# A mixture-of-experts decoder layer: who makes the low half of every weight chunk

## Chip, cores and metric

The kernel runs on one core of one Trainium2 chip. The metric is the device time of one execution in microseconds. Engines are named as the profile names them: PE is TensorE (matmul), PEld its weight load, DVE is VectorE, ACT is ScalarE, POOL is GpSimd, SP is the engine that issues most DMAs.

## The reference, cut to what matters

One decoder layer over 512 tokens of width 1024, all in float32: an input projection, an attention branch with 8 heads, a gated linear recurrence, their merge and output projection, then a mixture of 16 experts, then a small gated embedding and a last norm. The part in which most time goes is the mixture: a token is sent to its best group of four experts and there to the best two, and

```python
for e in range(N_EXPERTS):                      # 16 experts, 1024 x 512, 1024 x 512, 512 x 1024
    he = jax.nn.silu(ht @ w_gate[e]) * (ht @ w_up[e])
    y = y + combine[:, e:e + 1] * (he @ w_down[e])
```

## The kernel before, in words

**Weights come in chunks.** Every weight matrix is read from memory in chunks of 1 MB, 128 partitions x 2048 float32 columns; there are 127 of them. SP loads chunk c into a slot of a ring (`raw`, four slots at first and six from the expert stage on). TensorE multiplies in the type fp32r, which keeps fewer bits than float32, so each operand is split in two: a high half, which is the value cast to fp32r, and a low half, which is the value minus its high half. A product is then three matmuls, hi x hi, hi x lo and lo x hi (`mm3`, lines 1593 to 1595).

**Three engines split a chunk.** ACT writes the high half `whi` in one instruction of 2048 columns (`hi_part`, line 878). Then DVE subtracts columns 0 to 1535 (`lo_part`, line 1176) and POOL columns 1536 to 2047 (`lo_part`, line 737) into `wlo`. `whi` and `wlo` have three slots each, so the high half of chunk c waits until PE has used chunk c-3 (semaphore `w_used`). PE's `chunk` waits for `hi_ready` and for both parts of the low half, `lo_dve` and `lo_pool`; SP's `load` waits for both too before it overwrites a raw slot (lines 657 to 659).

**The order is written out by hand, engine by engine.** Each engine has its own list of instructions and runs it in order. In the first third (`JOBS`) the lists walk over the same jobs: projections, recurrence, attention heads. `job_splits` puts each chunk's split three chunks ahead of the job that uses it.

**The expert stage.** One expert takes one step and six chunks: two of w_up (U), two of the next expert's w_gate (G), two of w_down (D). In chunk numbers with c = `step_base(par)`: U is c and c+1, G is c+2 and c+3, D is c+4 and c+5. PE's order in a step is: 8 transposes of the next expert's token rows X (line 1793), U (24 matmuls), first half of G (12), 4 transposes of `he` (line 1827), second half of G (12), D (24). ACT's order is: sil, XT_hi (2), hi(c+2), hi(c+3), hi(c+4), heT_hi, hi(c+5), hi(c+6), hi(c+7), first half of Y. DVE's order (`dve_step`) is: XT_lo (2, line 1474), lo(c+2), lo(c+3), he (line 1491), lo(c+4), heT_lo (line 1496), lo(c+5), lo(c+6), lo(c+7), second half of Y (line 1507). POOL's order (`pool_step`) is: the copy of an index list (line 807), lo(c+2), the gather of the rows X of the expert after next (an indirect DMA issued by POOL, line 814), lo(c+3) to lo(c+7). SP's order is: write Y of an earlier expert (line 706, after DVE's Y), then the six loads (line 663), each after the low half of the chunk six before. 14 of the 16 steps stand in a hardware loop of two steps each on POOL and PE; the last two are written out, and their POOL part gathers nothing. ACT, DVE and SP have the first two steps written out as well.

**Around it.** POOL also makes some constants, the reciprocal roots of the norms (line 744), a few products of the recurrence (lines 771 to 776) and of the merge (line 781), and after the last expert the eight gathers of expert outputs (line 857), which stand behind its `lo_part(C_TAIL + 2)`.

Of the kernel before, what the change touches and what calls it, by code (L numbers as in the profile page):

```python
# [19 lines left out]
ALU = mybir.AluOpType  # L20
ACT = mybir.ActivationFunctionType
F32 = mybir.dt.float32
# [11 lines left out]
MORE_SLOTS = 6  # L34
SPLIT_SLOTS = 3
CH = 2048
DVE_COLS = 1536


class Banks:  # L40
# [15 lines left out]
def trunk(nc, x, p, norm_mix, w_in, conv_w, conv_b, w_rg_a, b_rg_a, w_rg_x, b_rg_x, rg_lambda,  # L56
# [4 lines left out]
    T = S // P  # L61
# [59 lines left out]
    def step_base(e):  # L121

        return C_MOE + 2 + PER_E * e
# [154 lines left out]
    with ExitStack() as ctx:  # L278
        def sem(name):
            return ctx.enter_context(nc.semaphore(name))  # L280
# [198 lines left out]
        free = [sem(f"bank{b}_free") for b in range(8)]  # L479
        raw_in = [sem(f"raw{s}_in") for s in range(MORE_SLOTS)]  # L480
        hi_ready = sem("hi_ready")
        lo_dve = sem("lo_dve_ready")
        lo_pool = sem("lo_pool_ready")
        w_used = sem("w_used")
        x_in = [sem(f"x_in{i}") for i in range(T)]
        params_in = sem("params_in")
# [102 lines left out]
        def wait_read(eng, key, it=0):  # L589

            b, r, _, _ = banks.at[key]
            eng.wait_ge(free[b], r + 1 + it * per_free[b])
# [9 lines left out]
        def job_splits(job, done, split):  # L602

            kind = job[0]
            if kind in ("xr", "xg"):
                c = chunk_of[kind, job[1] // 2]
            elif kind in ("q", "k", "v"):
                c = chunk_of[kind, job[1]]
            elif kind == "g":
                n = job[1] // 2  # L610
                c = chunk_of["ga", n] if n < 4 else chunk_of["gr", n - 4]
            elif kind == "yr":
                c = chunk_of["ro", job[1] // 4]
            else:
                return done
            while done < c + 3:
                split(done)
                done += 1
            return done
# [27 lines left out]
        def _(sp):  # L647
# [4 lines left out]
            def load(c, it, src):  # L652

                s = raw_slot[c]
                if raw_nth[c] > 1 or not isinstance(it, int) or it > 0:

                    last = c - (RAW_SLOTS if c < C_MORE else MORE_SLOTS)
                    sp.wait_ge(lo_dve, last + 1 + PER_IT * it)
                    sp.wait_ge(lo_pool, last + 1 + PER_IT * it)
                elif c >= C_MORE:  # L660
                    sp.wait_ge(w_used, C_MOE)
                dst = raw[s][:].rearrange("p (k n) -> p k n", k=src.shape[1])
                sp.dma_start(dst, src).then_inc(raw_in[s], 16)
# [67 lines left out]
        def _(pool):  # L731
            step = chained(pool, pool_chain)

            def lo_part(c, it=0):

                pool.wait_ge(hi_ready, c + 1 + PER_IT * it)
                pool.tensor_tensor(wlo[c % SPLIT_SLOTS][:, DVE_COLS:], raw[raw_slot[c]][:, DVE_COLS:],  # L737
                                   whi[c % SPLIT_SLOTS][:, DVE_COLS:].bitcast(F32),
                                   ALU.subtract).then_inc(lo_pool, 1)

            def root_of_ms(norm, i):

                pool.wait_ge(ms_done, T * norm + i + 1)
# [13 lines left out]
            pool.iota(token_id[:], pattern=[[P, T]], base=0, channel_multiplier=1).then_inc(consts_made, 1)  # L757
            for i in range(T):
                root_of_ms(0, i)
            lo_part(0)  # L760
            lo_part(1)


            done = 2
            for job in JOBS:
                done = job_splits(job, done, lo_part)
                if job[0] == "rg":
                    for m in (2 * job[1], 2 * job[1] + 1):

                        pool.wait_ge(ge_sq, m + 1)  # L770
                        step(pool.tensor_scalar(ge[m % 2][:], ge[m % 2][:], 0.044715, 1.0, ALU.mult, ALU.add))
                        pool.tensor_tensor(ge[m % 2][:], ge[m % 2][:], xgs[m % 2][:], ALU.mult).then_inc(ge_in, 1)
                    for m in (2 * job[1], 2 * job[1] + 1):
                        wait_read(pool, ("rgx", m))
                        pool.wait_ge(xc_ready, m + 1)
                        pool.tensor_tensor(ig[m % 2][:], ig[m % 2][:], xc[m % 2][:], ALU.mult).then_inc(ig_ready, 1)

            pool.wait_ge(gates_in[1], 16)
            for m in range(KD):
                wait_read(pool, ("yr", m))  # L780
                pool.tensor_tensor(gate_r[:, m, :], yr[:, m, :], gate_r[:, m, :], ALU.mult).then_inc(gated, 1)
            for c in range(done, chunk_of["wo", 0, 0] + 3):
                lo_part(c)

            pool.wait_ge(merged_ready, KD)
            pool.iota(iota_i[:], pattern=[[1, P]], base=0, channel_multiplier=0).then_inc(route_made, 1)
            for c in range(chunk_of["wo", 0, 0] + 3, C_MOE + 2):
                lo_part(c)
            for i in range(T):
                root_of_ms(1, i)  # L790
            lo_part(C_MOE + 2)
            wait_read(pool, "lists")
            pool.wait_ge(h2_out, 16 * T)

# [3 lines left out]
                                        bass.IndirectOffsetOnAxis(idx_now[par][:].bitcast(U32), 0))\  # L798
                    .then_inc(X_in[par], 16)

            def pool_step(par, it, e, last=False, more=True):
                c = step_base(par)
                if more:

                    wait_read(pool, "lists")
                    wait_full(pool, ("XT2", "first") if par == 0 else ("XT2", 0), it=it)
                    pool.tensor_copy(idx_now[par][:], token_of[:, bass.ds(e * 4 + 8, 1)]).then_inc(index_ready, 1)


                    pool.wait_ge(index_ready, it * 2 + par + 1)  # L810
                lo_part(c + 2, it)
                if more:
                    pool.wait_ge(h2_out, 16 * T)
                    pool.indirect_dma_start(X[par][:], None, h2_d,  # L814
                                            bass.IndirectOffsetOnAxis(idx_now[par][:].bitcast(U32), 0))\
                        .then_inc(X_in[par], 16)
                for j in range(3, 6 if last else 8):
                    lo_part(c + j, it)

            lo_part(C_MOE + 3)  # L820
            with pool.Fori(0, NE // 2 - 1) as it:
                pool_step(0, it, it * 2)
                pool_step(1, it, it * 2 + 1)
            pool_step(0, NE // 2 - 1, NE - 2, more=False)
            pool_step(1, NE // 2 - 1, NE - 1, last=True, more=False)
            lo_part(C_TAIL + 2)

            def over_pool(e, j, n):
                pool.tensor_copy(idx_now[0][:], token_of[:, bass.ds(e * 4 + j, 1)]).then_inc(over_index, 1)
# [25 lines left out]
            for i in range(T):  # L855
                for k in range(2):
                    pool.indirect_dma_start(yg[i][k][:], None, y_d,
                                            bass.IndirectOffsetOnAxis(slot_i[:, k, i:i + 1].bitcast(U32), 0))\
                        .then_inc(yg_in[i], 16)
            lo_part(C_TAIL + 3)  # L860
            for i in range(T):
                root_of_ms(2, i)
            lo_part(C_TAIL + 4)
            for i in range(T):
                root_of_ms(3, i)

# [303 lines left out]
        def _(dve):  # L1170
            step = chained(dve, dve_chain)

            def lo_part(c, it=0):

                dve.wait_ge(hi_ready, c + 1 + PER_IT * it)
                dve.tensor_tensor(wlo[c % SPLIT_SLOTS][:, 0:DVE_COLS], raw[raw_slot[c]][:, 0:DVE_COLS],  # L1176
                                  whi[c % SPLIT_SLOTS][:, 0:DVE_COLS].bitcast(F32),
                                  ALU.subtract).then_inc(lo_dve, 1)

            def mean_sq(norm, i):  # L1180
                dve.wait_ge(ss_done, T * norm + i + 1)
# [408 lines left out]
        def _(pe):  # L1590
# [6 lines left out]
            def chunk(c, k, it=0):  # L1597

                s = c % SPLIT_SLOTS
                n = c + 1 + PER_IT * it  # L1600
                pe.wait_ge(hi_ready, n)
                pe.wait_ge(lo_dve, n)
                pe.wait_ge(lo_pool, n)
                return [t[s][:].rearrange("p (k n) -> p k n", k=k) for t in (whi, wlo)]

            def used(ins):
# [364 lines left out]
```

## Time and profile before

| | us |
|---|---|
| time, median of the runs | 829.04 |
| time, lowest of the runs | 825.51 |
| span of the profiled execution, first to last instruction | 826.0 |
| of it the expert steps, 434.4 to 729.9 | 295.5 |

The profile's times are from the start of the span. The profiled execution's own time is not listed apart from its span; the lowest run is 0.5 us below the span and the median 3.0 us above it, so what lies around the span is small. In the timeline a row gives start, duration, engine, line, operation, written tile <- read tiles, sizes, count, and in brackets the idle time before and what ended it. The duration of a row that merges two instructions (x2) is that from the start of the first to the end of the last.

### The profile page before, as it was taken

Reading aid. Unit: us, or ns where it says so; the run is one execution under the profiler, and the core shown is the slowest. Engines: PE = TensorE matmul, PEld = TensorE weight load, DVE = VectorE, ACT = ScalarE, POOL = GpSimd, SP = SyncE. Lnnn points to the kernel's source line nnn. Section 1 sums busy time; section 2 is a strip of 40 time slices with the busy share of each in tenths; the row PEclk is TensorE's granted clock in tenths of the full one; section 3 lists DMA queues with packets and bytes.
Section 4 is the critical chain, followed back from the end, with each engine's and each line's share of the span. In section 5 each row is a group of like instructions: output and inputs, shape, how many; then the busy total and the mean of one; then the engine's idle time right before and its main releaser. Section 6 shows DMA issues by size and latency. Waiting matters only on the chain.

```text
span 826.0 us, 9955 instructions
## 1 busy us (share of the span) xinstructions
PE 749.9 (91%) x3403; PEld 604.0 (73%) x3403; DVE 552.5 (67%) x600; ACT 418.8 (51%) x447; POOL 339.8 (41%) x215
## 2 busy tenths in 40 slices
PE   4999999999999999999459999999999999988994
PEld 3877977788877878887147777777777777766783
DVE  5859474553355513954648999899999999864635
ACT  6383633442333423113317777777677667754623
POOL 3250500002110017112116777677777777786211
PEclk9999989999889999999859999999999999988998
DMA  8731322223122265321927999999999999967102
GB/s 249 227 103 51 127 70 98 89 77 102 52 77 76 77 203 206 102 102 28 412 95 246 364 375 362 371 372 369 371 369 382 369 377 371 384 252 267 65 1 102
DMA packets 55880, 173.30 MB, mean 210 GB/s; under 512 B 6792, under 2 KB 25768, under 8 KB 43432
## 3 DMA queue, kind: packets, MB, share of 16 engines
q1 hardware_dynamic: 46040, 146.13, 47.3%
q10 hardware_dynamic: 6352, 14.16, 4.8%
q0 software_dynamic: 3456, 12.58, 4.3%
q8 instruction: 20, 0.33, 0.2%
q14 instruction: 12, 0.10, 0.0%
HBM read 156.08 MB, written 16.78 MB: 209 GB/s over the span
## 4 chain that ended last, share of the span: by engine, by line
PE 61%; DVE 15%; issue 11%; ACT 7%; DMA 3%; POOL 2%; SPq 0%; DVEq 0%; ACTq 0%; POOLq 0%
PE bank L1593 18%; PE bank L1595 17%; PE bank L1594 17%; ACT whi L878 4%; DVE wlo L1176 4%; PE bank L1793 2%; PE bank L1694 1%; DVE heT_lo L1496 1%; DVE xc L1251 1%; DMA raw<-in_w_in_dram 1%; PE bank L1692 1%; DVE he L1491 1%; PE bank L1705 1%; PE bank L1691 1%; PE bank L1759 1%
## 5 line engine op out<-in xcount | busy, mean ns | idle before, releaser
L737 POOL TENSOR_TENSOR wlo<-raw,whi 128x512 fp32r<-128x512 f32 x127 | 257.0, 2031 | 387.4 <-ACT whi L878 387.0
L1176 DVE TENSOR_TENSOR wlo<-raw,whi 128x1536 fp32r<-128x1536 f32 x127 | 295.7, 2337 | 90.6 <-ACT whi L878 83.2
L878 ACT ACTIVATE whi<-raw 128x2048 fp32r<-128x2048 f32 x127 | 243.7, 1920 | 115.5 <-PE bank L1595 109.8
L1593 PE MATMUL bank<-whi,XT_hi 128*128 128x512 f32 x256 | 104.6, 408 | 8.8 <-POOL wlo L737 6.5
L1593 PE MATMUL bank<-hT_hi,whi 128*128 128x512 f32 x256 | 106.4, 416 | 4.2 <-POOL wlo L737 4.2
L1594 PE MATMUL bank<-hT_lo,whi 128*128 128x512 f32 x256 | 104.4, 408 | 0.0
L1595 PE MATMUL bank<-hT_hi,wlo 128*128 128x512 f32 x256 | 104.1, 407 | 0.0
L1595 PE MATMUL bank<-whi,XT_lo 128*128 128x512 f32 x256 | 100.8, 394 | 0.0
L1594 PE MATMUL bank<-wlo,XT_hi 128*128 128x512 f32 x256 | 100.4, 392 | 0.0
L1593 PEld LDWEIGHTS bank<-whi,XT_hi 128*128 128x128 f32 x256 | 48.5, 189 | 26.3 <-issue 15.8
L1593 PEld LDWEIGHTS bank<-hT_hi,whi 128*128 128x128 f32 x256 | 51.2, 200 | 16.3 <-issue 5.0
L1593 PE MATMUL bank<-whi,heT_hi 128*128 128x512 f32 x128 | 52.4, 410 | 10.8 <-DVE heT_lo L1496 10.7
L1595 PEld LDWEIGHTS bank<-hT_hi,wlo 128*128 128x128 f32 x256 | 50.9, 199 | 11.5
L1594 PEld LDWEIGHTS bank<-hT_lo,whi 128*128 128x128 f32 x256 | 50.9, 199 | 10.4
L1595 PEld LDWEIGHTS bank<-whi,XT_lo 128*128 128x128 f32 x256 | 48.3, 189 | 10.8
L1594 PEld LDWEIGHTS bank<-wlo,XT_hi 128*128 128x128 f32 x256 | 48.6, 190 | 8.9
L1595 PE MATMUL bank<-whi,heT_lo 128*128 128x512 f32 x128 | 51.1, 399 | 0.0
L1594 PE MATMUL bank<-wlo,heT_hi 128*128 128x512 f32 x128 | 50.9, 397 | 0.0
L1325 DVE TENSOR_TENSOR wT_lo<-bank,wT_hi 128x512 fp32r<-128x512 f32 (+1 forms) x24 | 13.0, 596 | 50.5 <-ACT wT_hi L1000 50.5
L972 ACT ACTIVATE stage<-bank 128x512 f32<-128x512 f32 x16 | 9.6, 598 | 72.5 <-PE bank L1595 72.5
L1593 PEld LDWEIGHTS bank<-whi,heT_hi 128*128 128x128 f32 x128 | 24.7, 193 | 21.6 <-issue 15.2
L814 POOL DMA_INDIRECT X<-h_scratch,idx_now x14 | 32.5, 2319 | 2.2 <-issue 1.9
(257 smaller groups left out, 1256.1 us busy)
## 6 DMA issues: line engine op xcount, KB each, us to landing
raw<-in_w_exp_gate_dram SPq DMA_DIRECT2D x32, 1024.0 KB, 7.2
raw<-in_w_exp_up_dram SPq DMA_DIRECT2D x32, 1024.0 KB, 7.3
raw<-in_w_exp_down_dram SPq DMA_DIRECT2D x32, 1024.0 KB, 6.9
raw<-in_w_in_dram SPq DMA_DIRECT2D x18, 1024.0 KB, 5.5
expert_out_scratch<-Y SPq DMA_DIRECT2D x16, 512.0 KB, 3.0
gates_scratch<-stage ACTq DMA_DIRECT2D x16, 256.0 KB, 2.4
raw<-in_w_out_dram SPq DMA_DIRECT2D x4, 1024.0 KB, 5.3
raw<-in_w_ple_gate_dram SPq DMA_DIRECT2D x4, 1024.0 KB, 11.3
```

Source lines behind the costliest of these rows:

```text
L737: pool.tensor_tensor(wlo[c % SPLIT_SLOTS][:, DVE_COLS:], raw[raw_slot[c]][:, DVE_COLS:], whi[c % SPLIT_SLOTS][:, DVE_COLS:].bitcast(F32), ...
L814: pool.indirect_dma_start(X[par][:], None, h2_d, bass.IndirectOffsetOnAxis(idx_now[par][:].bitcast(U32), 0))\
L878: act.activation(whi[c % SPLIT_SLOTS][:], raw[raw_slot[c]][:], copy).then_inc(hi_ready, 1)
L972: act.activation(stage[s][:], b[:], ACT.Sigmoid).then_inc(free_of(job), 1)
L1176: dve.tensor_tensor(wlo[c % SPLIT_SLOTS][:, 0:DVE_COLS], raw[raw_slot[c]][:, 0:DVE_COLS], whi[c % SPLIT_SLOTS][:, 0:DVE_COLS].bitcast(F32) ...
L1251: step(dve.scalar_tensor_tensor(out=xc[s][:], in0=xrp[s][:, j:j + S], scalar=taps[j], in1=xc[s][:], op0=ALU.mult, op1=ALU.add))
L1325: dve.tensor_tensor(wT_lo[:, cols], wb[:, 0:FILL[b]], wT_hi[:, cols].bitcast(F32), ALU.subtract).then_inc(free_of(("wT", h, b)), 1)
L1491: dve.tensor_tensor(he[:], b[:], sil[:], ALU.mult).then_inc(free_of(("U", par)), 1)
L1593: pe.matmul(dst, lhs[0], rhs[0], start=first, stop=False)
L1594: pe.matmul(dst, lhs[0], rhs[1], start=False, stop=False)
L1595: return pe.matmul(dst, lhs[1], rhs[0], start=False, stop=last)
L1793: ins = pe.transpose(b[:, P * k:P * k + P], X[par][:, 4 * a + k::KD], ident[:])
```

## The change

The column split is gone. DVE's `lo_part` subtracts all 2048 columns in one instruction and signals the one semaphore `lo_ready`; SP and PE wait for that alone. DVE's list keeps its order. POOL's list loses all 127 subtractions. What is left of `pool_step` is the index copy and the gather directly behind it; its first 14 steps are written out in Python instead of a hardware loop, with constant indices, and the last two steps, which gathered nothing, are empty.

```diff
@@ SP @@
-                    sp.wait_ge(lo_dve, last + 1 + PER_IT * it)
-                    sp.wait_ge(lo_pool, last + 1 + PER_IT * it)
+                    sp.wait_ge(lo_ready, last + 1 + PER_IT * it)
@@ POOL @@
-            def lo_part(c, it=0):
-
-                pool.wait_ge(hi_ready, c + 1 + PER_IT * it)
-                pool.tensor_tensor(wlo[c % SPLIT_SLOTS][:, DVE_COLS:], raw[raw_slot[c]][:, DVE_COLS:],
-                                   whi[c % SPLIT_SLOTS][:, DVE_COLS:].bitcast(F32),
-                                   ALU.subtract).then_inc(lo_pool, 1)
...
-            def pool_step(par, it, e, last=False, more=True):
-                c = step_base(par)
-                if more:
-
-                    wait_read(pool, "lists")
-                    wait_full(pool, ("XT2", "first") if par == 0 else ("XT2", 0), it=it)
-                    pool.tensor_copy(idx_now[par][:], token_of[:, bass.ds(e * 4 + 8, 1)]).then_inc(index_ready, 1)
-
-
-                    pool.wait_ge(index_ready, it * 2 + par + 1)
-                lo_part(c + 2, it)
-                if more:
-                    pool.wait_ge(h2_out, 16 * T)
-                    pool.indirect_dma_start(X[par][:], None, h2_d,
-                                            bass.IndirectOffsetOnAxis(idx_now[par][:].bitcast(U32), 0))\
-                        .then_inc(X_in[par], 16)
-                for j in range(3, 6 if last else 8):
-                    lo_part(c + j, it)
-
-            lo_part(C_MOE + 3)
-            with pool.Fori(0, NE // 2 - 1) as it:
+            def pool_step(par, it, e):
+
+                wait_read(pool, "lists")
+                wait_full(pool, ("XT2", "first") if par == 0 else ("XT2", 0), it=it)
+                pool.tensor_copy(idx_now[par][:], token_of[:, 4 * e + 8:4 * e + 9]).then_inc(index_ready, 1)
+
+
+                pool.wait_ge(index_ready, it * 2 + par + 1)
+                pool.wait_ge(h2_out, 16 * T)
+                pool.indirect_dma_start(X[par][:], None, h2_d,
+                                        bass.IndirectOffsetOnAxis(idx_now[par][:].bitcast(U32), 0))\
+                    .then_inc(X_in[par], 16)
+
+            for it in range(NE // 2 - 1):
                 pool_step(0, it, it * 2)
                 pool_step(1, it, it * 2 + 1)
-            pool_step(0, NE // 2 - 1, NE - 2, more=False)
-            pool_step(1, NE // 2 - 1, NE - 1, last=True, more=False)
-            lo_part(C_TAIL + 2)
@@ DVE @@
-                dve.tensor_tensor(wlo[c % SPLIT_SLOTS][:, 0:DVE_COLS], raw[raw_slot[c]][:, 0:DVE_COLS],
-                                  whi[c % SPLIT_SLOTS][:, 0:DVE_COLS].bitcast(F32),
-                                  ALU.subtract).then_inc(lo_dve, 1)
+                dve.tensor_tensor(wlo[c % SPLIT_SLOTS][:], raw[raw_slot[c]][:],
+                                  whi[c % SPLIT_SLOTS][:].bitcast(F32), ALU.subtract).then_inc(lo_ready, 1)
@@ PE @@
                 pe.wait_ge(hi_ready, n)
-                pe.wait_ge(lo_dve, n)
-                pe.wait_ge(lo_pool, n)
+                pe.wait_ge(lo_ready, n)
```

## Rows read from the trace of the kernel before

**Rows 1.** The page: busy time, share of the span and instructions of each engine.

```profile
PE 749.9 (91%) x3403; PEld 604.0 (73%) x3403; DVE 552.5 (67%) x600; ACT 418.8 (51%) x447; POOL 339.8 (41%) x215
```

**Rows 2.** Windows: length, busy PE, PEld, DVE, ACT, POOL, granted clock, DMA share, GB/s.

```profile
20.00:110.00 90.00, 85.94 (x417) 71.42 (x416) 63.47 (x94) 48.29 (x61) 29.14 (x20) 0.99 0.39 125
...
400.00:405.00 5.00, 2.61 (x10) 0.62 (x7) 1.43 (x9) 2.02 (x3) 1.19 (x1) 1.00 1.02 426
...
592.20:612.10 19.90, 18.58 (x86) 14.84 (x85) 18.35 (x12) 14.04 (x12) 13.94 (x9) 1.00 0.97 380
...
710.30:729.90 19.60, 19.38 (x90) 15.54 (x89) 16.53 (x12) 15.14 (x14) 17.69 (x7) 1.00 0.71 279
```

**Rows 3.** Timeline of PE in the expert stage.

```profile
454.65 1.04 PE L1793 MATMUL bank<-ident,X 128*128 128x128 f32 x8
...
582.14 0.63 PE L1827 MATMUL bank<-ident,he 128*128 128x128 f32 x4
...
583.09 0.47 PE L1593 MATMUL bank<-whi,XT_hi 128*128 128x512 f32 x1 [0.32 <-POOL wlo L737]
...
586.66 0.47 PE L1593 MATMUL bank<-whi,heT_hi 128*128 128x512 f32 x1 [0.56 <-DVE heT_lo L1496]
...
592.23 1.04 PE L1793 MATMUL bank<-ident,X 128*128 128x128 f32 x8
593.03 0.48 PE L1593 MATMUL bank<-whi,XT_hi 128*128 128x512 f32 x1
...
710.31 1.04 PE L1793 MATMUL bank<-ident,X 128*128 128x128 f32 x8
```

**Rows 4.** Timeline of DVE in one expert step.

```profile
576.26 1.76 DVE L1176 TENSOR_TENSOR wlo<-raw,whi 128x1536 fp32r<-128x1536 f32 x1 [0.58 <-ACT whi L878]
578.49 2.30 DVE L1176 TENSOR_TENSOR wlo<-raw,whi 128x1536 fp32r<-128x1536 f32 x1 [0.47 <-ACT whi L878]
...
581.31 4.51 DVE L1176 TENSOR_TENSOR wlo<-raw,whi 128x1536 fp32r<-128x1536 f32 x1
```

**Rows 5.** Timeline of POOL in the same step.

```profile
579.33 2.32 POOL L814 DMA_INDIRECT X<-h_scratch,idx_now  x1 [0.16 <-issue]
581.66 2.53 POOL L737 TENSOR_TENSOR wlo<-raw,whi 128x512 fp32r<-128x512 f32 x2
```

**Rows 6.** Waits from 455 to 730: total us, times, longest us.

```profile
ACT whi L878 <- PE bank L1595: 49.9, 56, 1.8
```

**Rows 7.** A w_up load: its issue, the high half that reads it, median landing.

```profile
594.77 1.09 SPq L663 DMA_DIRECT2D raw<-in_w_exp_up_dram  x2
...
605.89 1.92 ACT L878 ACTIVATE whi<-raw 128x2048 fp32r<-128x2048 f32 x1 [1.01 <-PE bank L1595]
...
raw<-in_w_exp_up_dram SPq DMA_DIRECT2D x2, 1024.0 KB, 6.9
```

**Rows 8.** DVE subtraction and multiplication: duration ns min/median/max, first and last start.

```profile
L1176 DVE TENSOR_TENSOR wlo<-raw,whi x127: 1743/2214/4518, 14.2 to 784.9; 128x1536 fp32r<-128x1536 f32 x127
...
L1265 DVE TENSOR_TENSOR th<-th,ig x4: 691/692/695, 59.5 to 107.1; 128x512 f32<-128x512 f32 x4
```

**Rows 9.** Timeline of DVE in the first stage.

```profile
27.54 1.27 DVE L1221 TENSOR_TENSOR lam<-lam 128x4 f32<-128x4 f32 x1
...
29.05 0.16 DVE L1221 TENSOR_TENSOR lam<-lam 128x4 f32<-128x4 f32 x1
```

**Rows 10.** Timelines of PE, ACT and POOL: end of D in two steps, and the tail.

```profile
591.75 0.60 ACT L1084 ACTIVATE Y<-bank 128x512 f32<-128x512 f32 x1
...
719.83 0.63 PE L1827 MATMUL bank<-ident,he 128*128 128x128 f32 x4
...
728.35 0.60 ACT L1084 ACTIVATE Y<-bank 128x512 f32<-128x512 f32 x1 [0.46 <-PE bank L1595]
...
746.20 5.77 POOL L737 TENSOR_TENSOR wlo<-raw,whi 128x512 fp32r<-128x512 f32 x2 [3.64 <-ACT whi L878]
752.12 0.96 POOL L857 DMA_INDIRECT yg<-expert_out_scratch,slot_i  x1
```

More of the change, by code:

```diff
@@ L36 @@
 CH = 2048
-DVE_COLS = 1536
 class Banks:
@@ L481, in trunk @@
         hi_ready = sem("hi_ready")
-        lo_dve = sem("lo_dve_ready")
-        lo_pool = sem("lo_pool_ready")
+        lo_ready = sem("lo_ready")
         w_used = sem("w_used")
@@ L759, in _ @@
                 root_of_ms(0, i)
-            lo_part(0)
-            lo_part(1)
-            done = 2
             for job in JOBS:
-                done = job_splits(job, done, lo_part)
                 if job[0] == "rg":
@@ L781, in _ @@
                 pool.tensor_tensor(gate_r[:, m, :], yr[:, m, :], gate_r[:, m, :], ALU.mult).then_inc(gated, 1)
-            for c in range(done, chunk_of["wo", 0, 0] + 3):
-                lo_part(c)
             pool.wait_ge(merged_ready, KD)
             pool.iota(iota_i[:], pattern=[[1, P]], base=0, channel_multiplier=0).then_inc(route_made, 1)
-            for c in range(chunk_of["wo", 0, 0] + 3, C_MOE + 2):
-                lo_part(c)
             for i in range(T):
                 root_of_ms(1, i)
-            lo_part(C_MOE + 2)
             wait_read(pool, "lists")
@@ L859, in _ @@
                         .then_inc(yg_in[i], 16)
-            lo_part(C_TAIL + 3)
             for i in range(T):
                 root_of_ms(2, i)
-            lo_part(C_TAIL + 4)
             for i in range(T):
```

## The prediction

> **What bounds the kernel now.** I read the page first: PE is busy for 91% of the span, DVE for 67%, POOL for 41% [rows 1]. So PE sets the time, and what can be won is its idle time. Then the windows, to see where that lies. From 20 to 110 us PE is busy 85.94 of 90 us; an expert step shows 18.58 of 19.90 us, at a granted clock of 1.00 and with the DMA engines busy 97% of the time [rows 2]. The page counts a matmul longer than it holds up the next, so I take the idle time from start times, in PE's timeline. Thirteen steps lie between the transposes at 454.65 and at 710.31: 255.66 / 13 = 19.67 us a step [rows 3]. There are 15 such steps; the sixteenth has no gate chunks.
>
> What would a step be if PE never waited? From 586.66 to 592.23 PE runs 24 matmuls in 5.57 us [rows 3]. About 0.08 of that is the restart, so one takes 0.229 us, and 72 take 16.5. The 8 transposes of X take 593.03 - 592.23 = 0.80, the 4 of `he` half of that, 0.4 [rows 3]. Together 17.7 us. So each step loses about 1.95 us, 29 us over 15 steps.
>
> Where does it lose them? PE's timeline names two ends of waits in this step: 0.32 us until POOL's low half (G, second chunk), and 0.56 us until `heT_lo` (D) [rows 3]; with the difference between the page's matmul length and the real spacing each is 0.2 to 0.3 us longer. A third, before the first chunk of G, shows in some steps only. Behind them stand DVE and POOL. DVE's subtraction of 1536 columns takes 1.76 us at 576.26, 2.30 at 578.49 and 4.51 at 581.31 [rows 4]. The last of these starts while POOL issues its gather (2.32 us) and then has two subtractions queued (2.53 us, to 584.19) [rows 5]. If DVE begins when they end, 584.19 + 1.76 = 585.95, which is its end within 0.13: it stands still until POOL is through. By these rows the two engines' subtractions exclude each other, and the split of the columns buys nothing. `heT_lo` is queued behind that long instruction, and PE's D behind `heT_lo`.
>
> There is a natural experiment. Step 15 gathers nothing. From the transposes of `he` to ACT's first half of Y it takes 728.35 - 719.83 = 8.52 us, where a normal step takes 591.75 - 582.14 = 9.61 [rows 3, 10]. With the gather gone, 1.09 us is back, though both engines still subtract.
>
> **The price of the new instruction.** The shortest of 1536 columns is 1.743 us; a 512-column operation with two SBUF inputs takes 0.692 [rows 8]. That is 1.03 ns a column, so 2048 columns take 1.743 + 0.53 = 2.27 us, 2.29 from the undisturbed 1.76 [rows 4]. Below that it can't go unless a column got cheaper; the upper bound is that none of the present stretching is POOL's, when 4 / 3 of the median 2.214 gives 2.95 us. I take 2.29, as step 15 and the arithmetic above both say that the stretching is POOL's.
>
> **One step walked through.** Time 0 is the start of U. PE alone: U to 5.5, first G chunk to 8.2, `he` transposes to 8.6, second G chunk to 11.4, D to 16.9, X transposes to 17.7. ACT finishes hi(c+2) at 2.8, hi(c+3) at 4.9. DVE: lo(c+2) 2.8 to 5.1, wanted at 5.4; lo(c+3) to 7.4, wanted at 8.5; `he` to 8.1, wanted at 8.1; lo(c+4) to 10.4, `heT_lo` to 11.1, wanted at 11.3; lo(c+5) 11.4 to 13.7, wanted at 14.0; lo(c+6) and lo(c+7) have over 1 us. All three waits go, but each is replaced by a margin of 0 to 0.3 us. DVE's own load is 6 x 2.29 and five operations of 0.68, 17.1 us, with handovers about 17.6. PE, DVE and their chain thus allow 17.7 to 18.0; I take 18.0.
>
> **What is late next: the transfers.** A step moves 380 GB/s x 19.9 us = 7.5 MB by this window, over others of the stage 0.96 of the time on average. Where nothing but transfers runs, the share reads 1.02 [rows 2]. So the DMA engines need 0.96 x 19.67 / 1.02 to 1.00 = 18.5 to 18.9 us a step, more than 18.0; I take 18.7. It doesn't bind at once. A w_up load is issued at 594.77, lands 6.9 us later, at 601.7, and its high half is cast at 605.89, so 4.2 us are in hand [rows 7]. The faster step takes some 1.6 of them, since Y's copy, which SP waits for ahead of this load, comes 0.4 us later and the cast 1.2 earlier; but the cast itself may slip about 1.5 before PE sees it. So some 4 us are left to spend, at 0.7 us a step: five or six steps run at 18.0, the other nine at 18.7. Step 15 loads less (share 0.71 [rows 2]) and already runs at about 18.5; it gains 0.6.
>
> Sum: 5 x 1.67 + 9 x 0.97 + 0.6 = 17.7 us. Bounds: all 15 steps at 17.8, 28 us; all at 18.9, 11 us. POOL's gather comes earlier in the step, beside Y's copy and XT_lo, and its rows are wanted only at 16.9; I cost it and the written-out loop at nothing.
>
> The Trainium skill speaks against any gain here: "DMA: Bandwidth & Descriptors" (its table at the top, HBM-per-NC limit) puts a core's share of memory bandwidth at about 358 GB/s, which by 7.5 MB a step would make the floor 20.9 us, above the present step. By that figure this trace could not read its 380 GB/s over a step and 426 where only transfers run [rows 2], so the measurement decides against the figure as a floor, and the rival on transfers below goes by rows.
>
> **Elsewhere.** In the first stage DVE is on the chain. Its 31 subtractions outside the expert steps grow by 0.53 us where POOL did not disturb them; but POOL's subtractions also held up others: a 128x4 operation takes 1.27 us at 27.54, where the next of its kind takes 0.16 [rows 9]. On the chain from 27 to 81 us I count two subtractions (+1.1) and four such hold-ups (-3.9). PE idles 4 us there [rows 2], so the gain is 0 to 3; I take 1. Attention leaves DVE idle half of the time: 0. In the tail, DVE's last subtraction ahead of Y is longer by 0.53 and `he` of the last expert later by 0.3; but the eight output gathers no longer wait behind POOL's two subtractions, which end at 751.97, directly before the first gather at 752.12, though Y's last rows landed before that [rows 10]: -0.7. Net 0, between -1 and +1.
>
> Total: 826.0 - 17.7 - 1 = 807.3 us of span, 18.7 less. Against the median of the runs, 3 us above the span, that is 810.3; I say 810.5.
>
> **Rivals.**
> (a) The transfers bind at once, as the 97% suggests: the stage gains the idle share only, 15 x 0.5 to 0.8 = 8 to 12 us, 817 to 821. For it: the share. Against: ACT's casts wait 49.9 us for PE and never for a load [rows 6], so slack must go first. If memory itself is the floor, nothing is won and the time is 826 to 829.
> (b) DVE takes POOL's place: `he` and `heT_lo`, queued behind instructions 0.5 us longer, are late in each step, since their margin is 0.0 to 0.2. Each could cost 0.3 to 0.5 a step: gain 5 to 10, 819 to 824.
> (c) Slower: the stretching isn't POOL's, and 2048 columns take 2.95 us. DVE's step is then 6 x 2.95 + 3.4 + 0.5 = 21.6 us, 1.9 above the present one: +29 us, 858. It decides from (19.67 - 3.9) / 6 = 2.63 us an instruction on. For it: the median of 2.21 and DVE's busy 18.35 of 19.90 us in a step [rows 2, 8]. Against: rows 4 and 5 and step 15.
> (d) No transfer limit at all: 17.8 us a step, 28 us, 800.
>
> **Chances.** Forecast, 804 to 815: 0.52. (a) 0.17, (b) 0.16, (d) 0.10, (c) 0.05. Faster by over 2% (about what a measurement of this kernel can tell from no change) means below 812.5, which cuts through the forecast: 0.42 of its 0.52 and all of (d) lie below, 0.53 in all. (a), (b) and the rest of the forecast are within 2%: 0.42. Slower: 0.05. The range 801 to 823 leaves out most of (c), half of (d) and the end of (b).
>
> **What the changed profile would show.** DVE's subtraction at 2.29 us with hardly any spread; POOL busy under 100 us; PE's steps at 18.0 at first and 18.7 later, with ACT's cast then waiting for a DMA, of w_up first; no wait of D for `heT_lo` over 0.2 us. I would be wrong if DVE's instruction were above 2.4 us, if PE's steps were above 19 with no waits for DMA (then (b)), or if the time went below 803.

## The result, and the profile after

The changed kernel takes 795.76 us (median of 4 runs, 795.24 to 798.31), the kernel before 828.46 beside it. The ratio is 0.962, 95% interval [0.959, 0.965]; one of the four runs of the kernel before took 1075.03 us and is left out of it, the other three took 825.51 to 829.04. The profiled execution took 796.13 us with a span of 794.4, so 31.6 us of span went (826.0 to 794.4), where 18.7 were forecast. The time lies below the range (801 to 823). The direction was right, the size was not.

The page of the changed kernel: busy time by engine, GB/s in 40 slices of the span, and the group of the new instruction (busy us, mean ns).

```profile
PE 736.0 (93%) x3403; PEld 603.9 (76%) x3403; DVE 531.8 (67%) x600; ACT 418.9 (53%) x447; POOL 71.1 (9%) x88
...
GB/s 255 240 107 53 112 50 144 58 103 67 107 66 81 93 79 318 86 153 0 223 285 146 299 420 410 414 421 416 415 404 413 417 417 410 381 277 266 15 1 106
...
L1144 DVE TENSOR_TENSOR wlo<-raw,whi 128x2048 fp32r<-128x2048 f32 x127 | 290.4, 2297 | 81.2 <-ACT whi L846 72.1
```

DVE does 512 columns more per chunk and is busy 21 us less than before [rows 1]; one instruction takes 2.297 us. The eleven slices from 457 to 675 us, in the expert steps, now move 404 to 421 GB/s.

PE's timeline of the changed kernel: the transposes that open expert steps, and those of `he`.

```profile
430.12 1.04 PE L1759 MATMUL bank<-ident,X 128*128 128x128 f32 x8
...
572.48 1.04 PE L1759 MATMUL bank<-ident,X 128*128 128x128 f32 x8
...
581.56 0.63 PE L1793 MATMUL bank<-ident,he 128*128 128x128 f32 x4
...
590.23 1.04 PE L1759 MATMUL bank<-ident,X 128*128 128x128 f32 x8
...
679.00 1.04 PE L1759 MATMUL bank<-ident,X 128*128 128x128 f32 x8
```

From 572.48 to 590.23 a step takes 17.75 us (five of them from 590.23 to 679.00 take 17.75 each), against 19.67 [rows 3]. No row of this step has a bracket: PE waits for nothing, and 17.75 is the 17.7 us that PE needs by itself. Late steps are as short as early ones, so nothing took over after a few.

DVE's timeline in the same step; in brackets the idle time before, and what ended it.

```profile
574.11 0.68 DVE L1474 COPY Y<-bank 128x512 f32<-128x512 f32 x1
574.71 1.28 DVE L1441 TENSOR_TENSOR XT_lo<-bank,XT_hi 128x512 fp32r<-128x512 f32 x2
576.17 4.50 DVE L1144 TENSOR_TENSOR wlo<-raw,whi 128x2048 fp32r<-128x2048 f32 x2 [0.18 <-ACT whi L846]
580.58 0.69 DVE L1458 TENSOR_TENSOR he<-bank,sil 128x512 f32<-128x512 f32 x1
581.18 2.28 DVE L1144 TENSOR_TENSOR wlo<-raw,whi 128x2048 fp32r<-128x2048 f32 x1
583.38 0.69 DVE L1463 TENSOR_TENSOR heT_lo<-bank,heT_hi 128x512 fp32r<-128x512 f32 x1
```

The subtraction between `he` and `heT_lo` takes 2.28 us; before it was 4.51 with a quarter fewer columns [rows 4]. POOL's timeline shows what is left there:

```profile
573.66 0.58 POOL L785 COPY idx_now<-token_of 128x1 int32<-128x1 int32 x1 [15.94 <-PE bank L1759]
574.51 0.97 POOL L790 DMA_INDIRECT X<-h_scratch,idx_now  x1 [0.27 <-POOL idx_now L785]
```

The issue of the gather takes 0.97 us instead of 2.32 [rows 5].

Waits of the changed kernel between 440 and 700 us: total, times, longest.

```profile
ACT whi L846 <- PE bank L1562: 32.4, 59, 0.8
...
DVE wlo L1144 <- ACT whi L846: 16.3, 36, 0.7
```

ACT still waits for PE (49.9 us before [rows 6], in another window) and never for a load.

**The ledger.** I line up the same work in both traces (us from the start of the span; before, after, difference so far):

| | before | after | so far |
|---|---|---|---|
| last matmul on the columns of the input projection starts (in the 290s) | 294.36 | 293.38 | -0.98 |
| first transposes of X | 423.94 | 419.08 | -4.9 |
| second step begins | 434.37 | 430.12 | -4.3 |
| end of the last D | 746.95 | 713.91 | -33.0 |
| span | 826.0 | 794.4 | -31.6 |

The expert stage gave 28.8 us, the stretch around 300 us gave 3.8 and what lies ahead of it 1.0. The tail took 1.4 back, and the start of the first expert 0.6: three more of its matmuls than before start 0.43 us apart, the spacing at the lower clock level, instead of 0.23. Of these the forecast had only the 1.0 at its size.

The 3.8 us: in the chain of the kernel before, PE's next block waits for a round trip through memory.

```profile
295.87 4.24 DMA gates_scratch<-stage
300.13 0.39 ACTq L1007
300.55 0.61 ACTq L1007
...
303.80 0.51 PE bank L1593
304.31 0.43 PE bank L1594
```

That write lands after 4.24 us. PE idles for 2.03 us, and its next matmuls start 0.43 us apart instead of 0.23: the granted clock from 303 to 307 us is 0.64, a part of the time at the lower of its two levels. The late landing makes 2.2 of the 3.8 us, these matmuls the rest. In the changed kernel the same write is issued at 294.89 and the read that waits for it at 296.93, 2.0 us later, and PE runs through. Does this follow from the change? `unrolled_only` has the long landing too (issued 295.84, read at 299.67); `gather_first` has not (295.83 and 297.85), though it keeps every POOL subtraction, and nor has `cols_1792`. In the eleven other kernels the read comes 2.0 us after the write. Each kernel has one profiled execution, so whether the long landing belongs to a kernel or to an execution is not shown, and what lengthens it stays open.

### The profile page after: what moved, and what is told of

It is laid out like the page before. It is cut to its first block, busy times and chain, and to the rows that moved or that the text cites. A ratio compares the mean times of both kernels' runs of the same rounds, so it can differ in the third digit from the quotient of the medians.

```text
span 794.4 us, 9525 instructions
## 1 busy us (share of the span) xinstructions
PE 736.0 (93%) x3403; PEld 603.9 (76%) x3403; DVE 531.8 (67%) x600; ACT 418.9 (53%) x447; POOL 71.1 (9%) x88
## 3 DMA queue, kind: packets, MB, share of 16 engines
q1 hardware_dynamic: 46040, 146.13, 47.9%
## 4 chain that ended last, share of the span: by engine, by line
PE 82%; DVE 8%; ACT 3%; DMA 3%; issue 3%; POOL 1%; SPq 0%; POOLq 0%; DVEq 0%; ACTq 0%
PE bank L1560 24%; PE bank L1562 24%; PE bank L1561 24%; PE bank L1759 2%; PE bank L1660 2%; DMA raw<-in_w_in_dram 1%; PE bank L1658 1%; PE bank L1671 1%; PE bank L1793 1%; ACT whi L846 1%; PE bank L1657 1%; PE bank L1725 1%; DMA yg<-expert_out_scratch,slot_i 1%; PE bank L1661 1%; DVE h L1331 1%
## 5 line engine op out<-in xcount | busy, mean ns | idle before, releaser
L1144 DVE TENSOR_TENSOR wlo<-raw,whi 128x2048 fp32r<-128x2048 f32 x127 | 290.4, 2297 | 81.2 <-ACT whi L846 72.1
L1560 PE MATMUL bank<-whi,heT_hi 128*128 128x512 f32 x128 | 50.7, 396 | 1.5 <-DVE heT_lo L1463 1.5
L766 POOL TENSOR_TENSOR gate_r<-yr,gate_r 128x512 f32<-128x512 f32 x8 | 11.5, 1453 | 219.0 <-DMA gate_r<-gates_scratch 215.2
L1273 DVE TENSOR_TENSOR_SCAN left<-rest,ones 128x512 f32<-128x512 f32 (+3 forms) x32 | 24.5, 812 | 9.3 <-ACT rest L960 9.3
```

The costliest lines, as they stand in the source:

```text
L1144: dve.tensor_tensor(wlo[c % SPLIT_SLOTS][:], raw[raw_slot[c]][:], whi[c % SPLIT_SLOTS][:].bitcast(F32), ALU.subtract).then_inc(lo_ready, 1)
L1273: dve.tensor_tensor_scan(left[:, left_at[i]:left_at[i] + w][:, ::-1], rest[:, z_at[i]:z_at[i] + w][:, ::-1], ones[:, 0:1].broadcast_to([P, ...
L1560: pe.matmul(dst, lhs[0], rhs[0], start=first, stop=False)
```

## The experiments

Three theories come back in several expectations; each names its other rivals itself. L (lock): DVE's subtraction and POOL's subtraction exclude each other, so the split bought nothing. O (order): they exclude each other, and what counts is who stands in line first, above all behind the gather, whose issue holds back three subtractions of POOL. D (transfers): the floor of a step by transfers is 18.5 to 18.9 us (D1, the forecast) or that of the bytes, about 17.4 (D2). Steps are means between transposes of X, from the second of them on (of the last eleven in `transfers_alone`). The medians are of four runs, of ten in `unrolled_only` and of two in `transfers_alone`.

| run | median us | ratio, 95% | step us |
|---|---|---|---|
| unrolled_only | 827.41 | 1.000 [0.998, 1.003] | 19.68 |
| gather_first | 809.19 | 0.980 [0.975, 0.985] | 18.54 |
| dve_two_parts | 797.11 | 0.964 [0.960, 0.968] | 17.78 |
| pool_unrelated_work | 842.41 | 1.019 [1.014, 1.023] | 20.95 |
| pool_memset | 795.54 | 0.961 [0.957, 0.965] | 17.75 |
| transfers_alone | 779.45 | 0.943 [0.937, 0.949] | 17.38 |
| cols_1792 | 834.02 | 1.010 [1.003, 1.017] | 20.47 |
| cols_1024 | 916.80 | 1.111 [1.105, 1.118] | 25.3 |
| cols_1792_gather_first | 798.33 | 0.965 [0.960, 0.970] | 17.94 |
| tail_order | 797.30 | 0.964 [0.959, 0.969] | 17.75 |
| tail_and_loads | 794.03 | 0.958 [0.954, 0.961] | 17.75 |

**unrolled_only** is the kernel before with POOL's loop written out.

```diff
-            with pool.Fori(0, NE // 2 - 1) as it:
+            for it in range(NE // 2 - 1):
...
```

> The kernel before with POOL's loop of expert steps written out with constant indices, and nothing else changed. Theory L (the two engines' subtractions exclude each other, and that is the whole gain): no change, 825 to 831, expert step 19.6 to 19.7 us. Theory U (the loop on POOL cost something that the change took away): a step falls by 0.3 us or more, time under 822. All theories that put the gain on the gather's place also expect no change here.

Ratio 1.000 [0.998, 1.003], on 10 runs: this part of the change is worth nothing that can be measured.

**gather_first** is the same with the gather ahead of `lo_part(c + 2)`. All 127 POOL subtractions stay.

```diff
-                lo_part(c + 2, it)
                 if more:
...
-                for j in range(3, 6 if last else 8):
+                for j in range(2, 6 if last else 8):
```

> As unrolled_only, and POOL issues the gather of X directly behind its index copy, ahead of its lo(c+2), as the changed kernel does; POOL still subtracts 512 columns of every chunk. Theory L: the gather no longer queues two subtractions behind it, but both engines still exclude each other; as in step 15 of the kernel before, which gathers nothing, a step loses about 1.1 us and is 18.5, time 826 - 16 = 810 to 814. Theory G (the gather's place is all of it): the step is 17.75 and the time 796 to 800. If neither matters: 826 to 830.

18.2 us less than `unrolled_only`: over half of the gain, for two edited lines. In the profiled executions 16.1 us of it lie in 14 expert steps, and 2.2 ahead of them, where `unrolled_only` has the long landing. POOL's timeline in it, and then DVE's:

```profile
564.18 0.98 POOL L813 DMA_INDIRECT X<-h_scratch,idx_now  x1 [0.27 <-POOL idx_now L807]
565.19 8.08 POOL L737 TENSOR_TENSOR wlo<-raw,whi 128x512 fp32r<-128x512 f32 x3
```

```profile
569.25 0.68 DVE L1490 TENSOR_TENSOR he<-bank,sil 128x512 f32<-128x512 f32 x1
569.85 2.25 DVE L1175 TENSOR_TENSOR wlo<-raw,whi 128x1536 fp32r<-128x1536 f32 x1
572.03 0.68 DVE L1495 TENSOR_TENSOR heT_lo<-bank,heT_hi 128x512 fp32r<-128x512 f32 x1
```

The gather now falls beside Y's copy and XT_lo and takes 0.98 us, and DVE's 4.51 us instruction is 2.25. The two engines still stand in each other's way, but now POOL pays: its subtractions take 2606 ns in the mean (2031 before), DVE's 2025 (2337 before). That is the better bargain, though not because POOL is idle, since it stands open for 47.9 of the 50 us from 500 to 550: `he` and `heT_lo` no longer queue behind a long instruction of DVE. What the step still lacks to 17.75 us lies with POOL, whose subtraction holds 27.5% of the chain that ended last from 500 to 690 us.

**dve_two_parts** is the changed kernel with DVE's instruction cut at column 1536; POOL does none.

```diff
-                dve.tensor_tensor(wlo[c % SPLIT_SLOTS][:], raw[raw_slot[c]][:],
+                dve.tensor_tensor(wlo[c % SPLIT_SLOTS][:, 0:1536], raw[raw_slot[c]][:, 0:1536],
...
+                dve.tensor_tensor(wlo[c % SPLIT_SLOTS][:, 1536:], raw[raw_slot[c]][:, 1536:],
```

> The changed kernel with DVE's subtraction cut in two instructions on DVE, 1536 and 512 columns, both by DVE. Each pair costs 1.76 + 0.69 less 0.07 of overlap, 2.38 us in place of 2.29. Theory L: it is who does the columns that matters and not the number of instructions; DVE's load of a step is 17.1 + 0.5 = 17.6 us, the margin of `he` (0.0 to 0.1 us) is gone, so PE loses 0 to 0.3 us a step: 796 to 801. If the single long instruction were the gain, the time would go back towards 828.

The parts take 1763 and 710 ns, 0.18 us more than one instruction, and the time is that of the changed kernel within its interval. That it is one instruction matters little; that POOL does none of it takes 12.1 us off `gather_first`.

**pool_unrelated_work** gives the changed kernel six POOL subtractions a step (14 steps) that read and write tiles which nobody waits for.

```diff
+                for j in range(2, 8):
+                    pool.wait_ge(hi_ready, step_base(par) + j + 1 + PER_IT * it)
+                    step(pool.tensor_tensor(over_lo[:, 0:HALF], x2[:, 0, 0:HALF], x2[:, 1, 0:HALF], ALU.subtract))
```

> The changed kernel, with POOL doing six subtractions of 128x512 a step in the first 14 expert steps that read other data in SBUF, write to a scratch tile and are waited for by nobody; each starts when a high half is ready, as the old ones did. Theory L: DVE's subtraction is held up though it depends on nothing of POOL. The two kinds share one path, 6 x (2.29 + 1.28) = 21.4 us a step, so a step is 21 to 23 us, DVE's mean subtraction 2.9 us or more, and the time 840 to 870, slower than the kernel before. Rival W (PE merely waited for POOL's late part, the engines don't disturb each other): no change, 796 to 798, step 17.75.

46.6 us more than the changed kernel, 15 more than the kernel before beside it (827.75). Nothing waits for these subtractions, and from 440 to 700 us PE never waits for X. DVE's timeline, then POOL's:

```profile
564.18 0.68 DVE L1461 TENSOR_TENSOR he<-bank,sil 128x512 f32<-128x512 f32 x1
564.78 3.82 DVE L1147 TENSOR_TENSOR wlo<-raw,whi 128x2048 fp32r<-128x2048 f32 x1
568.52 0.68 DVE L1466 TENSOR_TENSOR heT_lo<-bank,heT_hi 128x512 fp32r<-128x512 f32 x1
569.12 9.34 DVE L1147 TENSOR_TENSOR wlo<-raw,whi 128x2048 fp32r<-128x2048 f32 x3
...
578.99 1.27 DVE L1444 TENSOR_TENSOR XT_lo<-bank,XT_hi 128x512 fp32r<-128x512 f32 x2
```

```profile
562.36 2.75 POOL L790 DMA_INDIRECT X<-h_scratch,idx_now  x1 [0.27 <-POOL idx_now L785]
565.13 15.86 POOL L795 TENSOR_TENSOR over_lo<-x 128x512 fp32r<-128x512 f32 x6
```

POOL's six take 15.86 us, 2.64 each (1.30 us when it goes first, 3.2 when it waits out one of DVE's); DVE's subtractions of this step take 2.28 to 3.82 us, and their mean over the run is 2814 ns against 2297.

**pool_memset** is the same with an instruction that writes as much and reads nothing.

```diff
-                    step(pool.tensor_tensor(over_lo[:, 0:HALF], x2[:, 0, 0:HALF], x2[:, 1, 0:HALF], ALU.subtract))
+                    step(pool.memset(over_raw[:, 0:HALF], 0.0))
```

> pool_unrelated_work with a memset of 128x512 in SBUF (a write with no input read) in place of each of POOL's six subtractions of a step. If any SBUF access of POOL excludes DVE's subtraction, a step is over 18.5 us and the time over 808. If only reading does, DVE's subtraction stays at 2.29 us and the time at 796 to 799.

795.54 us: no effect. DVE's subtraction and the memset on the page of this run:

```profile
L1147 DVE TENSOR_TENSOR wlo<-raw,whi 128x2048 fp32r<-128x2048 f32 x127 | 291.0, 2302 | 79.0 <-ACT whi L849 70.7
...
L795 POOL MEMSET over_raw<- 128x512 f32 x84 | 44.2, 527 | 172.9 <-ACT whi L849 172.9
```

In its timeline a memset starts at 569.69, inside a DVE subtraction that runs from 569.60 to 571.89, and both have their usual length. So it isn't POOL's waits or its writes that hold DVE. What the subtraction has and the memset lacks is the reading of SBUF. A memset (0.53 us) is also shorter than a subtraction (1.30), but DVE's mean of 2302 ns shows no stretching at all. And not every DVE instruction is held: in `pool_unrelated_work` XT_lo, which reads one input from PSUM, takes its usual 1.27 us at 578.99, in the middle of POOL's six subtractions. The Trainium skill has this as a rule ("SBUF — State Buffer", SBUF: two separate sides): the port pair that the two engines share is an exclusive lock, which whoever starts first keeps for the whole instruction, and a DVE operation with two SBUF inputs meets it only against a GpSimd operation that reads SBUF. The two runs agree with the second half of it, 2814 ns against 2302. That the one in line waits out whole instructions shows most plainly in `cols_1024` below, where the order of the profile's start times does not decide who goes first.

**transfers_alone** keeps every load, cast and gather of the changed kernel. It leaves out the low products of the experts (hi x hi alone, 24 matmuls a step) and three quarters of DVE's subtraction there.

```diff
-                        ins = mm3(b[:], [t[par][:, kk, :] for t in (XT_hi, XT_lo)], [t[:, k, :] for t in w],
-                                  kk == 0, kk == KD - 1)
+                        ins = pe.matmul(b[:], XT_hi[par][:, kk, :], w[0][:, k, :], start=kk == 0, stop=kk == KD - 1)
...
```

> The changed kernel with the work of the expert steps cut down and all transfers kept: PE multiplies only high half by high half (24 matmuls a step in place of 72), DVE subtracts 512 columns of each expert chunk in place of 2048. It measures what a step costs the DMA engines. Theory D1 (the forecast's arithmetic: busy share of the step divided by the share where only transfers run): a step stays at 18.5 to 18.9 us, which the changed kernel's 17.75 already speaks against. Theory D2 (bytes at the best rate seen, 7.34 MB at 426 GB/s): 17.2 to 17.5 us, so the changed kernel is 0.3 to 0.5 us from its next bound. Theory D3 (the transfers are far from a bound): ACT's list, 6 x 1.92 and five of 0.6, ends the step at 15 to 16.5.

A step takes 17.38 us in the mean of the last eleven. The first three take only 13.99, 14.09 and 16.02: the loads in hand when the steps begin are worth 8.0 us. The window from 550 to 600 us (columns as in [rows 2]), then its waits from 440 to 700:

```profile
550.00:600.00 50.00, 33.49 (x105) 22.34 (x104) 20.63 (x32) 39.64 (x33) 3.69 (x6) 0.70 1.01 422
```

```profile
ACT whi L846 <- DMA raw<-in_w_exp_up_dram: 31.4, 28, 1.8
...
ACT whi L846 <- DMA raw<-in_w_exp_down_dram: 13.5, 13, 1.3
```

Only now does ACT wait for loads, at 422 GB/s: this is the floor, and D2 holds. The bytes of a step are 7.34 MB (six chunks of 1.049, 0.52 of Y, 0.52 of X); 7.34 MB / 422 GB/s = 17.4 us.

**cols_1792** and **cols_1024** are the kernel before with one number changed.

```diff
-DVE_COLS = 1536
+DVE_COLS = 1792
```

> The kernel before with the split at 1792 columns: DVE does 1792 (2.03 us), POOL 256 (about 0.7 us). Theory L: the pair takes 2.7 us of the shared path in place of 3.05, and the queue behind the gather is shorter by 1.2 us, so a step is 18.4 to 19.0 us and the time 808 to 818. Theory P (the engines work side by side and PE waits for the later of two): DVE's part is longer by 0.27 us, so no gain, 826 to 832.

> The kernel before with the split at 1024 columns: DVE 1024 (1.22 us), POOL 1024 (2.5 us). Theory L: 3.7 us of the shared path a chunk, 22.3 a step, and the gather; a step of 21.5 to 24 us, 855 to 895. Theory P: POOL's 6 x 2.5 us and the gather are 17.4 us a step beside DVE's 11, so PE is nearly free: 815 to 832.

The first came out with the wrong sign: less work on POOL, more time. The second went the right way and further than expected. DVE's timeline of `cols_1024`, then POOL's, show the lock at its plainest:

```profile
576.87 8.49 DVE L1176 TENSOR_TENSOR wlo<-raw,whi 128x1024 fp32r<-128x1024 f32 x1
```

```profile
577.23 7.05 POOL L737 TENSOR_TENSOR wlo<-raw,whi 128x1024 fp32r<-128x1024 f32 x3
```

An instruction of 1.23 us alone is open for 8.49 and ends 1.08 us after POOL's three do. It opened 0.36 us before the first of them, while POOL issued its gather, and still came behind all three, which follow each other without a pause: a start in the profile doesn't mean that the engine runs.

Why further than expected? Two steps of `cols_1024` by windows (columns as in [rows 2]), and PE's timeline:

```profile
541.96:568.23 26.27, 20.93 (x85) 16.57 (x84) 20.25 (x12) 13.96 (x12) 18.56 (x9) 0.87 0.78 279
593.23:617.13 23.90, 18.52 (x85) 14.80 (x84) 20.24 (x12) 13.96 (x12) 18.55 (x9) 1.00 0.81 293
```

```profile
661.55 0.77 PE L1593 MATMUL bank<-whi,heT_hi 128*128 128x512 f32 x1 [3.69 <-DVE heT_lo L1496]
662.11 0.63 PE L1594 MATMUL bank<-wlo,heT_hi 128*128 128x512 f32 x1
```

PE waits 3.69 us for `heT_lo` behind that instruction, and then runs at the lower of its two clock levels, 0.43 us a matmul. The two steps at a granted clock of 1.00 take 23.9 and 23.5 us, inside the 21.5 to 24 that were expected; the other twelve, at 0.87 to 0.93, take 25.0 to 26.4. So the waits are as L has them, and the rest is the clock.

POOL's timeline of `cols_1792`, then PE's:

```profile
559.65 2.59 POOL L814 DMA_INDIRECT X<-h_scratch,idx_now  x1 [0.15 <-issue]
562.25 5.93 POOL L737 TENSOR_TENSOR wlo<-raw,whi 128x256 fp32r<-128x256 f32 x3
```

```profile
564.96 0.47 PE L1593 MATMUL bank<-whi,XT_hi 128*128 128x512 f32 x1 [1.86 <-POOL wlo L737]
```

I had priced POOL's part by its columns. But an instruction of 256 columns takes 2146 ns in the mean, as long as one of 512 (2031), because most of it is standing behind a DVE instruction, and that one is longer now. Behind the gather three such stand, and PE waits 1.86 us for one. Here too a part is the clock: five of the 14 steps run at a granted clock of 0.92 and take 21.5 to 22.1 us, the nine at 1.00 take 20.0. That is still 0.3 us above the kernel before, so the sign stands, but more than half of the step's excess is PE's clock after its longer waits.

**cols_1792_gather_first** joins this split to `gather_first`: if the order is what turned the sign, the sign must turn back here.

> gather_first with the split at 1792 columns, POOL on 256. cols_1792 was slower than the kernel before (834), against theory L's sum of works. Theory O (the engines exclude each other and what counts is who comes first: there POOL came out of its gather after DVE had begun, so its small part waited out a whole instruction of DVE and PE waited 1.86 us for it): without the gather in between, the pair is done 2.03 + 0.56 = 2.6 us after the high half, against 2.87 at 1536 columns and 2.29 for DVE alone, so a step lies between 18.54 and 17.75, 18.0 to 18.5, time 800 to 808. If a POOL part is late by itself at any size: above 812.

798.33 us, 36 less than `cols_1792` (some 8 of them the clock, which is 1.00 here), and a little below what was expected; the step is 17.94. POOL does 256 columns of each chunk, at 2338 ns each, and costs 2.6 us in all.

**tail_order** and **tail_and_loads** try to win the tail's 1.4 us back. The first moves DVE's last subtractions behind `he`, `heT_lo` and Y; the second also holds SP's last two weight loads back until the gathers have landed.

```diff
+            sp.wait_ge(yg_in[T - 1], 32)
+            for j, src in enumerate(tail_chunks[3:]):
+                load(C_TAIL + 3 + j, 0, src)
```

> The changed kernel with DVE's list changed behind the 15th step: in the last expert `he` and heT_lo come ahead of the second low half of w_down, the second half of Y ahead of the low half of tail chunk 1, and that of tail chunk 2 behind pT_lo. By the changed kernel's trace PE idles 2.2 us ahead of the transposes of `he` because DVE has two subtractions in front, and Y's copy (which the output gathers wait for) starts 2.2 us late behind another. Expected: 1.5 us from `he`, 1.3 from Y, 2.8 in all, 792 to 795. If the gathers' issue on POOL (8 x 1.25 us) or the product pp on PE sets the end instead: 794 to 797, no change that can be measured.

> tail_order, and SP issues the last two of the five tail loads only after the output gathers have landed. In tail_order Y's last write was issued 3.4 us earlier than in the changed kernel but took 5.55 us in place of 2.63, since it came among the tail loads. Theory Q (the write queues with the loads): it lands in 2.6 to 3 us again, the gathers start about 3 us earlier than in the changed kernel and the time is 791 to 794. If something else stretches the write: 795 to 798. If the late loads hold up PE: above 798.

`tail_order` gains nothing: Y is copied some 3 us earlier, but its write, issued at 712.87 beside the loads ahead of it, takes 5.55 us instead of 2.63. `tail_and_loads` gets the 2.64 back; its first gather then takes 2.94 us to issue, and the median is 1.7 us below the changed kernel's, with overlapping intervals. I call that not settled.

## Why the prediction was right and wrong, step by step

**What bounds it, and the idle time.** Right. PE was to need 17.7 us a step and lose 1.95; without waits it takes 17.75.

**The two subtractions exclude each other, and `heT_lo` waits behind it.** Right, and shown by `pool_unrelated_work` against `pool_memset`. Taken in this order the gain splits as 0 (loop written out), 18.2 (the gather's place), 12.1 (POOL's columns) and 1.4 (one instruction for two, within the noise). I had costed the gather's place at nothing; with POOL's subtractions still there it is the larger part. How the gain would split in the other order, no run shows.

**The price of 2.29 us.** Right, 2.297; rival (c) is out.

**The margins of 0 to 0.3 us.** Right: from 440 to 700 us PE waits for neither `he` nor `heT_lo`; rival (b) is out. I took 18.0 of 17.7 to 18.0, and it was 17.75, 0.25 a step too much.

**"What is late next: the transfers."** This is the step that failed, though the transfers did not bind at once either: rival (a) is out, since ACT never waits for a load. I divided the DMA engines' busy share by the share where only transfers run and got 18.5 to 18.9 us. The floor measured is 17.38. The share isn't proportional to the bytes: it read 0.94 to 0.97 at 366 to 380 GB/s before and 1.01 at 422 in `transfers_alone`. By the share the kernel before stood 6% under the limit (0.96 / 1.02), by the rate 12% (373 / 422, from 7.34 MB in 19.67 us). I had the right figure in hand, 426 GB/s where only transfers run [rows 2], and 7.5 MB / 426 = 17.6 us (the 7.5 were read off one window; the chunks add up to 7.34), but used it only against a figure from elsewhere. The Trainium skill has that figure too ("HBM Reference", Specifications): a core that streams alone measures about 425 GB/s, well above the 358 that it has beside a busy neighbour; the 422 here agrees. The loads in hand were mis-sized as well: I had some 4 us, and `transfers_alone` spends 8.0 before it is held. In numbers: nine steps forecast at 18.7 ran at 17.75 (8.6 us), five at 18.0 (1.3 us), so 14 steps gave 27.1 us where 17.1 were forecast. Step 15 gave 0.8 (18.53 to 17.74) where 0.6 was forecast. The sixteenth, which had no term, gave another 0.9 (18.11 to 17.17): 28.8 in all. Rival (d), "no transfer limit at all", 17.8 us a step and 28 us, is what happened in this stage, since the limit lies 0.4 us below what PE needs; I gave it 0.10. (Its 0.10 and the 0.42 beside it make 0.52, not the 0.53 of the chances.)

**Elsewhere.** Up to 290 us the gain is 0.98, where I had 1, but that is luck: PE was 2.2 us ahead at 99 us, at the end of the first stage, and lost over half of that in the attention, which I had costed at 0. The round trip at 300 us (3.8) was in no term; it went in this execution without following from any step of mine. Without it the time would be some 799.5 us, still below the range. The tail was forecast at 0 and cost 1.4. One term was wrong there: the output gathers did not wait for POOL's subtractions. Before, Y's write landed at 751.22 and the first gather was issued at 752.12; after, 718.87 and 719.67. That is 0.9 us before and 0.8 after, so the 0.7 I had counted was not to be had. The copy of Y comes 1.62 us after the last D instead of 0.88 (0.74 more, I had 0.53), and the sums over the gathered rows end 18.2 us after the first gather instead of 17.3.

**Next.** Transfers need 17.4 us a step and PE 17.75, so once the loads in hand are spent, less work for PE is worth 0.4 us a step. They come on top: `transfers_alone` runs its 14 steps in 235.7 us, the changed kernel in 248.9.

## What to carry to other kernels

Before dividing an elementwise job over DVE and POOL, ask whether both read SBUF, DVE with two inputs: then the split adds no speed, and what decides is who stands in line behind whom, above all around a DMA that POOL issues. A floor is to be computed from bytes over the best rate seen in the trace, or measured by cutting the other work out, not from the busy share of the DMA engines. And price a POOL instruction in such a pair by the wait for DVE's instruction, not by its columns.

## What was not expected of the hardware

- POOL's issue of the same indirect DMA takes 0.97 us beside Y's copy and XT_lo, which read PSUM, and in the mean 2.3 to 2.6 beside DVE's subtractions with two SBUF inputs (1.8 in `cols_1024`, where they are shorter).
- A memset of 128x512 on POOL (0.53 us) and DVE's subtraction go side by side at full speed.
- A POOL subtraction of 256 columns takes as long as one of 512 next to a busy DVE (2146 and 2031 ns).
- PE's longer waits can cost twice: behind waits of 1.9 to 3.7 us its matmuls ran at the lower clock level, 0.43 us apart instead of 0.23, in 12 of the 14 steps of `cols_1024` and 5 of those of `cols_1792`.
- A write of 256 KB took 4.24 us to land in the kernel before (3.8 in `unrolled_only`) and 2.0 in the others, with the same neighbours in the program; its cause stays open.
